# State products moved behind the out projection, and a weight ring of nine places, in a layer on eight cores

## The chip, the cores and the metric

The kernel runs on the 8 cores of one Trainium2 chip. Each core has a matrix engine (TensorE, PE in the profile), a vector engine (VectorE, DVE), an activation engine (ScalarE, ACT), a slower general one (GpSimd, POOL) and SyncE (SP), which here only issues transfers. They work in parallel on a shared on-chip memory (SBUF) and pass semaphores to each other; products land in 8 banks of a second memory (PSUM, `PS` in the code). Seven cores share the prompt, one has the sample; all run the same program and none waits for another. The metric is the device time of the slowest core in microseconds (us), as the median of several runs.

## The reference

One layer for 512 new frames and 64 frames of a running stream, model width 1024. All data are 32-bit floats.

```python
def swiglu_half(x, pre_g, w_gate, w_up, w_down, post_g):
    h = rms_norm(x, pre_g)
    u = jax.nn.silu(h @ w_gate) * (h @ w_up)
    return x + 0.5 * rms_norm(u @ w_down, post_g)
...
    # mlstm_chunk
    w_state = jnp.exp(b[..., -1] + m - m_new)
    w_row = jnp.exp(b[..., -1:] - b + ig - m_new[..., None])
    C_new = w_state[..., None, None] * C + jnp.einsum('bhs,bshv,bshk->bhvk', w_row, v, k)
    n_new = w_state[..., None] * n + jnp.einsum('bhs,bshk->bhk', w_row, k)
...
    # run_layer
    x = swiglu_half(x, *ff1)
    mo, proj = mixer_projections(rms_norm(x, mix_pre_g), ...)
    h_m, attn, new_state = token_mix(proj)
    h_m = rms_norm(h_m, m_head_g) * jax.nn.sigmoid(mo)
    merged = jnp.concatenate([h_m, attn], axis=-1)
    x = x + rms_norm(merged @ w_out, mix_post_g)
    x = swiglu_half(x, *ff2)
```

The new states `C_new` and `n_new` are outputs. Nothing else in the layer reads them.

## The kernel before

Each core computes the first feed-forward and the keys and values for up to 512 frames, and from there on only its own 74 rows (`OWN`): attention scores in 5 groups of 128 rows (8 heads of 74 frames), four mLSTM heads, the out projection, the second feed-forward. Weights come as 32-bit values and are split on the chip into a high part (by ACT, `split_hi`, line 1191) and a low part (by DVE, `split_lo`, line 1196); each product is then three passes of PE (`passes`). Five split buffers (`NSPLIT`) stand between the splits and PE: a split waits until PE has used the chunk five before (`w_used`).

From the out projection on, weights are loaded in blocks of 1 MB, two chunks each: 4 blocks for the out projection, 22 for gate and up, 11 for down, 37 in all. SyncE issues them in order (`stream_sp`, line 1177) into a ring of 7 places. The places are parts of the on-chip memory that earlier steps give up, so the first load into each waits for such a step: the sixth (load 5, place `KW`) for the state products (`m["st_T"]`), and load 6 stands behind it in the queue. A later load waits until DVE has split the place's last block (`w_lo`).

The order on every engine is written out by hand. On PE the end of the mixer is: scores of the groups, `turned(g)` (the transposes of group g's probabilities, L1546), the transposes of the head results (L1584), `states()` (L1567: 16 products `KW` by `VT` into banks 0 and 1), `turned(3)`, `turned(4)`, and the out projection (L1634) with the products of probabilities and latents (L1605) in its midst. These write banks 0, 1, 4 and 5 and therefore wait for `m["st"]`, the state update on DVE (L2123), which reads the state products. DVE scales each group's probabilities (L2067) ahead of its transposes and copies them out behind (L2074).

Behind the out projection PE has nothing to do until the new residual is there: ACT sums squares, DVE scales and adds (L2154), PE transposes the residual (L1645), DVE applies the gain (L2165), ACT and DVE split it into high and low (L2168), and the gate and up products (L1672) begin. `keep_busy(bank, n)` (L444) fills the gaps with n products of constants that nobody reads.

Of the kernel before, what the change touches and what calls it, by code (L numbers as in the profile page):

```python
# [16 lines left out]
KD = D // P  # L17
# [5 lines left out]
TILES = T // P  # L23
# [136 lines left out]
def build(nc, a, outs):  # L160
    (o_y, o_kv, o_kr, o_C, o_m) = outs
    ctx = ExitStack()
    with ctx:
        def sem(name):
            return ctx.enter_context(nc.semaphore(name))
# [109 lines left out]
        for i in range(NRAW):  # L275
# [71 lines left out]
        QNOPE = r_uf("QNOPE", [OWN, AH, NOPE])  # L347
        QROPE = r_uf("QROPE", [OWN, AH, ROPE])
        r_sq = Region(rb_at, work_end)
        QRM = r_sq("QRM", [QKM, AO])  # L350
# [21 lines left out]
        RING = [place(f"RING{i}", [P, 2, D], offset=at) for i, at in enumerate(  # L372
            (raw_at, raw2_at, kf_at, past_at, ktt_at, kw_at, vt_at))]
        R_RAW0, R_RAW2, R_KF, R_PAST, R_KTT, R_KW, R_VT = range(len(RING))

# [30 lines left out]
        raw_in = [sem(f"raw_in{i}") for i in range(NRAW)]  # L406
        ring_in = [sem(f"ring_in{i}") for i in range(len(RING))]
        w_hi, w_lo, w_used = sem("w_hi"), sem("w_lo"), sem("w_used")
# [731 lines left out]
        def raw_slot(c):  # L1140
            if c >= NMIX:
                b = (c - NMIX) // 2
                return RING[b % len(RING)][:, (c - NMIX) % 2]
            return RAW[c % NRAW][:, 0:chunk_width(c)]

        def stream_sp(sp):
            sp.wait_ge(ff["used"], nth_product(GJOB[JF - 1], P3))
            for c, (name, i) in enumerate(CHUNK_OF):
                if c >= NRAW:
                    sp.wait_ge(w_lo, c - NRAW + 1)  # L1150
                elif c == 2:

                    raw_freed(sp, ff, NJ - 1 if NJ % 2 else NJ - 2)
                elif c == NEARLY:
                    sp.wait_ge(ff["used"], PRODUCTS)
                sp.dma_start(raw_slot(c), a["w_" + name][i]).then_inc(raw_in[c % NRAW], 16)

            def last_split(*slots):
                return max(c for c in range(NMIX) if c % NRAW in slots) + 1


            for b in range(len(TAIL) // 2):
                if b in (R_RAW0, R_RAW2):
                    sp.wait_ge(w_lo, last_split(*((0, 1) if b == R_RAW0 else (2, 3))))
                elif b == R_KF:
                    sp.wait_ge(m["s_T"], 1)
                    sp.wait_ge(m["vk_T"], 2 * TILES - 1)
                elif b == R_PAST:
                    sp.wait_ge(w_used, NMIX)
                elif b == R_KTT:  # L1170
                    sp.wait_ge(m["kw"], 1)
                elif b == R_KW:
                    sp.wait_ge(m["st_T"], 1)
                elif b >= len(RING):
                    sp.wait_ge(w_lo, NMIX + 2 * (b - len(RING)) + 2)
                name, i = TAIL[2 * b]
                sp.dma_start(RING[b % len(RING)][:], a["w_" + name][i // 2]).then_inc(ring_in[b % len(RING)], 16)

        def raw_ready(eng, c):
            if c >= NMIX:  # L1180
                b = (c - NMIX) // 2
                eng.wait_ge(ring_in[b % len(RING)], 16 * (b // len(RING) + 1))
            else:
                eng.wait_ge(raw_in[c % NRAW], 16 * (c // NRAW + 1))
# [168 lines left out]
        def mix_pe(pe):  # L1353
# [207 lines left out]

            def states():
                pe.wait_ge(m["kw"], 1)
                pe.wait_ge(m["os"], 1)
                for h in range(MH):
                    for t in range(TILES):
                        last = nc.tensor.matmul(PS[:, h // 3, h % 3 * VP:(h % 3 + 1) * VP], KW[:, t * MH + h, :], VT[:, t, h, :],  # L1567
                                                start=t == 0, stop=t == TILES - 1)
                last.then_inc(m["st_T"], 1)

            scores(0)
# [13 lines left out]
            last.then_inc(m["mt_T"], 1)  # L1585
            states()
            turned(3)
# [12 lines left out]
            pe.wait_ge(m["exp"], len(GROUPS))  # L1600
            pe.wait_ge(m["st"], 1)
            for k in range(KC):
# [25 lines left out]
        def token_products(pe, c, x_hi, x_lo, k, last_k, halves=(0, 1)):  # L1628

            chunk_ready(pe, c)  # L1630
            for b in halves:
# [5 lines left out]
                if b == 1:  # L1637
                    last.then_inc(w_used, 1)

        def ffn2_pe(pe):  # L1640
            keep_busy(0, 6)
            for b in range(2):
# [4 lines left out]
                last.then_inc(o["x2_T"], 1)  # L1647
            keep_busy(0, 3)

# [10 lines left out]
            for g in range(NBLOCK):  # L1660
                if g >= 2:
                    pe.wait_ge(o["ug"], g - 1)
                for i in range(BLOCK_CHUNKS):
# [3 lines left out]
                    for j in range(2):  # L1667
                        k = 2 * i + j
                        if g == 0 and k % (KD // 2) == 0:
                            pe.wait_ge(o["h2_lo"], 1 + k // (KD // 2))  # L1670
                        for s, (w, x) in enumerate(passes(hi[:, j], lo[:, j], H2_HI[:, k], H2_LO[:, k])):
                            last = nc.tensor.matmul(PS[0:OWN, g % 2, :], x, w, start=k == 0 and s == 0, stop=k == KD - 1 and s == 2)  # L1672
                    last.then_inc(w_used, 1)
# [196 lines left out]
        def ffn2_act(act):  # L1870
# [19 lines left out]
            for g in range(NBLOCK):  # L1890
# [10 lines left out]
                if g >= 2:  # L1901
                    act.wait_ge(o["ug"], g - 1)
                nc.scalar.activation(SG[:, g % 2], PS[0:OWN, g % 2, 0:GB], ACT.Silu, scale=X2_INV).then_inc(o["silu"], 1)
            for c in range(D0 + BLOCK_CHUNKS, D0 + BLOCK_CHUNKS + 2):
# [13 lines left out]
        def mix_dve(dve):  # L1918
# [200 lines left out]

            dve.wait_ge(m["st_T"], 1)  # L2120
            for h in range(MH):
                w = CARRY[:, (h + 1) * OWN - 1:(h + 1) * OWN]
                last = V.scalar_tensor_tensor(out=CN[:, h], in0=C0T[:, h], scalar=w,  # L2123
                                              in1=PS[:, h // 3, h % 3 * VP:(h % 3 + 1) * VP], op0=ALU.mult, op1=ALU.add)
            last.then_inc(m["st"], 1)
            for c in range(NMIX + 3, NMIX + 6):
# [30 lines left out]
        def ffn2_dve(dve):  # L2157
# [8 lines left out]
            for b, ks in enumerate(TILE_HALVES):  # L2166
                dve.wait_ge(o["h2_hi"], b + 1)
                V.tensor_tensor(H2_LO[:, ks], H2[:, ks], H2_HI[:, ks].bitcast(F32), ALU.subtract).then_inc(o["h2_lo"], 1)  # L2168
            split_lo(dve, G0 + 3)
            dve.wait_ge(o["sq"], 3)  # L2170
# [10 lines left out]
            for g in range(NBLOCK):  # L2181
# [10 lines left out]
                if g >= 2:  # L2192
                    dve.wait_ge(o["u_T"], g - 1)
                V.scalar_tensor_tensor(out=U2[:, g % 2], in0=PS[0:OWN, g % 2, GB:2 * GB], scalar=X2_INV, in1=SG[:, g % 2],
                                       op0=ALU.mult, op1=ALU.mult).then_inc(o["ug"], 1)
# [8 lines left out]
        def mix_pool(pool):  # L2204
# [225 lines left out]
```

## Time and profile before

| | us |
|---|---|
| median of 3 runs | 625.25 (624.8 to 626.48) |
| profiled execution | 625.67 |
| span of its slowest core (3), first to last instruction | 623.6 |
| the other cores' spans | 618.1 (core 7) to 623.2 (core 2) |
| busy on core 3: PE, DVE, ACT | 605.2 (97%), 514.3 (82%), 380.7 (61%) |
| chain that ended last, by engine | PE 87%, DVE 5%, DMA 3%, ACT 3% |
| mean granted clock of PE | 0.990 on core 3, 0.996 on core 7 |
| read from memory on core 3 | 92.65 MB, 150 GB/s over the span |

The profiled execution took 2.07 us more than the span of its slowest core. A span is cut into 40 slices of 15.6 us; the mixer's last part lies in slices 29 to 34, the second feed-forward in 34 to 40. The granted clock is a share of 2.4 GHz; 0.50 is the lower of its two levels, 1.2 GHz. "Idle before" in square brackets names how long the engine had waited and for whom.

### The profile page before, as it was taken

To read this page: it belongs to the slowest core of one execution; us is meant where nothing else is said; L and a number is where in the kernel's file an instruction comes from. 1 tells how busy PE (TensorE), PEld (TensorE's weight loads), DVE (VectorE), ACT (ScalarE), POOL (GpSimd) and SP (SyncE) were. 2 spreads that over 40 slices of the span, in tenths; PEclk is the share of its full clock that TensorE was granted. 3 is DMA by queue.
4 is the path that set the end of the run, shared out by engine and by line. 5 is a ranking of instruction groups with operands and counts; after the bars stand their busy time and mean duration, and the time that the engine had idled before them with its cause. 6 is when DMAs were issued, how large, how long until landed. Compare 5 with 4: busy or idle time off the path is not lost.

```text
span 623.6 us, 10945 instructions; the slowest of 8 cores (618.1 to 623.6 us)
## 1 busy us (share of the span) xinstructions
PE 605.2 (97%) x4150; PEld 531.1 (85%) x4150; DVE 514.3 (82%) x729; ACT 380.7 (61%) x679; POOL 19.4 (3%) x40
## 2 busy tenths in 40 slices
PE   5999999999999999999999999999999899999996
PEld 4899999999999999999989999886786576666663
DVE  2699999889999999899999989678515748999995
ACT  3467666666756555566655656487433747887874
POOL 4000000000000000000000001200002000000000
PEclk9899999999999999999999999999999899999999
DMA  7342422443342324343427430649406097999990
GB/s 215 91 119 69 136 74 79 123 131 99 106 118 86 119 86 136 85 120 84 119 69 222 170 111 30 208 146 264 173 1 219 3 299 239 300 337 344 348 326 21
DMA packets 68666, 94.00 MB, mean 151 GB/s; under 512 B 2680, under 2 KB 59059, under 8 KB 63752
## 3 DMA queue, kind: packets, MB, share of 16 engines
q1 hardware_dynamic: 67168, 90.37, 46.4%
q0 software_dynamic: 1264, 2.88, 1.7%
q8 instruction: 33, 0.54, 0.3%
q14 instruction: 17, 0.14, 0.1%
q10 hardware_dynamic: 184, 0.06, 0.0%
HBM read 92.65 MB, written 0.65 MB: 150 GB/s over the span
## 4 chain that ended last, share of the span: by engine, by line
PE 87%; DVE 5%; DMA 3%; ACT 3%; issue 1%; SPq 0%; DVEq 0%; ACTq 0%
PE PS L553 48%; PE PS L1672 10%; PE PS L1634 6%; PE PS L1455 4%; PE PS L1386 4%; PE PS L599 3%; DMA X<-in_x_cols 2%; PE PS L1339 2%; PE PS L421 2%; PE PS L1605 1%; DMA RAW<-in_w_mo 1%; PE PS L1534 1%; PE PS L1567 1%; PE PS L1324 1%; ACT W_HI L1191 1%
## 5 line engine op out<-in xcount | busy, mean ns | idle before, releaser
L553 PE MATMUL PS<-HHI,WQ_HI 128*128 128x256 f32 x560 | 158.5, 283 | 0.0
L553 PE MATMUL PS<-HLO,WQ_HI 128*128 128x256 f32 x560 | 158.5, 283 | 0.0
L553 PE MATMUL PS<-HHI,WQ_LO 128*128 128x256 f32 x560 | 158.5, 283 | 0.0
L655 ACT ACTIVATE WQ_HI<-SB 128x512 fp32r<-128x512 f32 (+1 forms) x128 | 78.4, 613 | 53.3 <-DVE SB L704 31.2
L553 PEld LDWEIGHTS PS<-HHI,WQ_HI 128*128 128x128 f32 x560 | 107.5, 192 | 0.0
L553 PEld LDWEIGHTS PS<-HLO,WQ_HI 128*128 128x128 f32 x560 | 107.5, 192 | 0.0
L553 PEld LDWEIGHTS PS<-HHI,WQ_LO 128*128 128x128 f32 x560 | 107.5, 192 | 0.0
L1196 DVE TENSOR_TENSOR W_LO<-RING,W_HI 128x1024 fp32r<-128x1024 f32 x74 | 87.9, 1218 | 9.9 <-ACT W_HI L1191 9.0
L553 PE MATMUL PS<-UHI,WQ_HI 128*128 128x256 f32 x308 | 87.8, 285 | 1.1 <-DVE ULO L777 0.5
L553 PE MATMUL PS<-ULO,WQ_HI 128*128 128x256 f32 x308 | 87.1, 283 | 0.0
L553 PE MATMUL PS<-UHI,WQ_LO 128*128 128x256 f32 x308 | 87.1, 283 | 0.0
L1191 ACT ACTIVATE W_HI<-RING 128x1024 fp32r<-128x1024 f32 x74 | 75.7, 1054 | 5.9 <-PE PS L1634 5.8
L553 PEld LDWEIGHTS PS<-UHI,WQ_HI 128*128 128x128 f32 x308 | 59.0, 192 | 2.7 <-issue 2.4
L655 ACT ACTIVATE WQ_HI<-RAWP 128x512 fp32r<-128x512 f32 (+1 forms) x96 | 58.1, 606 | 4.6 <-PE PS L553 3.2
L553 PEld LDWEIGHTS PS<-ULO,WQ_HI 128*128 128x128 f32 x308 | 59.1, 192 | 0.0
L553 PEld LDWEIGHTS PS<-UHI,WQ_LO 128*128 128x128 f32 x308 | 59.1, 192 | 0.0
L637 ACT ACTIVATE SNS<-PS 128x256 f32<-128x256 f32 x64 | 24.7, 385 | 47.3 <-PE PS L553 47.2
L690 DVE TENSOR_TENSOR WQ_LO<-SB,WQ_HI 128x1024 fp32r<-128x1024 f32 (+1 forms) x32 | 38.1, 1190 | 11.6 <-ACT WQ_HI L655 11.5
L709 DVE TENSOR_TENSOR SB<-SB,RAWP 128x512 f32<-128x512 f32 (+1 forms) x64 | 42.9, 670 | 0.6
L674 DVE TENSOR_TENSOR WQ_LO<-RAWP,WQ_HI 128x1024 fp32r<-128x1024 f32 (+1 forms) x32 | 38.0, 1186 | 0.8 <-ACT WQ_HI L655 0.7
L704 DVE TENSOR_TENSOR SB<-RAWP 128x1024 f32<-128x1024 f32 (+1 forms) x32 | 37.9, 1185 | 0.0
L683 DVE TENSOR_TENSOR WQ_LO<-SB,WQ_HI 128x1024 fp32r<-128x1024 f32 (+1 forms) x32 | 37.9, 1185 | 0.0
(367 smaller groups left out, 1172.8 us busy)
## 6 DMA issues: line engine op xcount, KB each, us to landing
RING<-in_w_gu SPq DMA_DIRECT2D x22, 1024.0 KB, 9.6
RAWP<-in_w_ff_gate SPq DMA_DIRECT2D x22, 512.0 KB, 5.6
RAWP<-in_w_ff_up SPq DMA_DIRECT2D x22, 512.0 KB, 6.8
RING<-in_w_dn SPq DMA_DIRECT2D x11, 1024.0 KB, 12.9
RAWP<-in_w_ff_down SPq DMA_DIRECT2D x8, 1024.0 KB, 6.6
RING<-in_w_out SPq DMA_DIRECT2D x4, 1024.0 KB, 7.4
RAWP<-in_w_ff_down SPq DMA_DIRECT2D x4, 768.0 KB, 5.5
X<-in_x_cols SPq DMA_DIRECT2D x4, 512.0 KB, 7.9
```

The costliest lines, as they stand in the source:

```text
L553: last = nc.tensor.matmul(PS[:, bank, 0:HT], w, h, start=i in (P1, P7, P2) and k == 0 and s == 0, stop=k == n - 1 and s == 2, skip_group_c ...
L655: nc.scalar.activation(wide(WQ_HI[:, i], n), src, ACT.Copy).then_inc(f["w_hi"], 1)
L674: nc.vector.tensor_tensor(wides(WQ_LO[:, P2:P4 + 1:2], n), quarter[:, at_[A12]:4:at_[A22] - at_[A12]], wides(WQ_HI[:, P2:P4 + 1:2], n).bit ...
L683: nc.vector.tensor_tensor(wides(WQ_LO[:, P7:P6 + 1], n), wides(SB[:, 0:3:2], n), wides(WQ_HI[:, P7:P6 + 1], n).bitcast(F32), ALU.subtract) ...
L690: nc.vector.tensor_tensor(wides(WQ_LO[:, P5:P3 + 1:2], n), wides(SB[:, 1:4:2], n), wides(WQ_HI[:, P5:P3 + 1:2], n).bitcast(F32), ALU.subtr ...
L704: nc.vector.tensor_tensor(wides(SB[:, 0:2], n), quarter[:, 0:4:3], quarter[:, at_[A21]:at_[A21] + 1].to_broadcast([P, 2, n, P]), ALU.add). ...
L709: nc.vector.tensor_tensor(wide(SB[:, s + 1], n), wide(SB[:, s], n), quarter[:, at_[(A11, A12)[s - 1]]], ALU.add).then_inc(f["s_done"], 1)
L1191: nc.scalar.activation(W_HI[c % NSPLIT][:, 0:n], raw_slot(c), ACT.Copy).then_inc(w_hi, 1)
L1196: nc.vector.tensor_tensor(W_LO[c % NSPLIT][:, 0:n], raw_slot(c), W_HI[c % NSPLIT][:, 0:n].bitcast(F32), ALU.subtract).then_inc(w_lo, 1)
L1386: last = nc.tensor.matmul(PS[:, 4 + h % 2, :], w, x, start=k == 0 and i == 0, stop=k == KD - 1 and i == 2)
L1634: last = nc.tensor.matmul(PS[0:OWN, 6 + b, :], x, w[:, cols], start=k == 0 and i == 0, stop=k == last_k and i == 2)
L1672: last = nc.tensor.matmul(PS[0:OWN, g % 2, :], x, w, start=k == 0 and s == 0, stop=k == KD - 1 and s == 2)
```

## The change

- `states()` leaves the mixer and runs behind the out projection in the place of the six filler products. It still writes banks 0 and 1.
- The products of probabilities and latents wait for `m["os"]` (ACT's copy of the head outputs out of banks 0 and 1) in place of `m["st"]`.
- The state update on DVE moves from the mixer to behind the low halves of the second feed-forward's activations. The gate and up products go to banks 4 and 5, and the three remaining fillers to bank 3.
- The store of the states is queued on GpSimd behind the load of `FF2_POST`.
- The ring has 9 places. `KW` and `VT`, which the state products read, come last and take their first blocks as loads 14 and 15; until then the ring turns over 7 places, of which `ROPE` and `ROWS` are new. Load 5 waits for the last scores, the head outputs and three small stores, load 6 for the normalised heads.

```diff
@@ ring
-            (raw_at, raw2_at, kf_at, past_at, ktt_at, kw_at, vt_at))]
-        R_RAW0, R_RAW2, R_KF, R_PAST, R_KTT, R_KW, R_VT = range(len(RING))
+            (raw_at, raw2_at, kf_at, past_at, ktt_at, rope_at, rows_at + 4096, kw_at, vt_at))]
+        R_RAW0, R_RAW2, R_KF, R_PAST, R_KTT, R_ROPE, R_ROWS, R_KW, R_VT = range(len(RING))
+        early, blocks = R_KW, len(TAIL) // 2
+        RING_SLOT = [(b % early if b < 2 * early else (b - 2 * early + R_KW) % len(RING)) for b in range(blocks)]
+        RING_TURN = [RING_SLOT[:b].count(RING_SLOT[b]) for b in range(blocks)]
...
@@ def stream_sp(sp):
-            for b in range(len(TAIL) // 2):
+            for b, (slot, turn_) in enumerate(zip(RING_SLOT, RING_TURN)):
+                if turn_:
+                    last_use = max(e for e in range(b) if RING_SLOT[e] == slot)
+                    sp.wait_ge(w_lo, NMIX + 2 * last_use + 2)
...
-                elif b == R_KW:
+                elif slot == R_ROPE:
+                    sp.wait_ge(m["sc"], len(GROUPS))
+                    sp.wait_ge(m["o_T"], 1)
+                    sp.wait_ge(o["stored"], 3 * 16)
+                elif slot == R_ROWS:
+                    sp.wait_ge(m["hn"], 1)
+                else:
                     sp.wait_ge(m["st_T"], 1)
-                elif b >= len(RING):
-                    sp.wait_ge(w_lo, NMIX + 2 * (b - len(RING)) + 2)
...
@@ def mix_pe(pe):
             last.then_inc(m["mt_T"], 1)
-            states()
             turned(3)
             turned(4)
...
-            pe.wait_ge(m["st"], 1)
+            pe.wait_ge(m["os"], 1)
             for k in range(KC):
...
@@ behind mix_pe
+        def states(pe):
+            pe.wait_ge(m["kw"], 1)
+            pe.wait_ge(m["oc_a"], 1)
+            pe.wait_ge(m["oc_d"], 1)
+            for h in range(MH):
+                for t in range(TILES):
+                    last = nc.tensor.matmul(PS[:, h // 3, h % 3 * VP:(h % 3 + 1) * VP], KW[:, t * MH + h, :], VT[:, t, h, :],
+                                            start=t == 0, stop=t == TILES - 1)
+            last.then_inc(m["st_T"], 1)
+
         def ffn2_pe(pe):
-            keep_busy(0, 6)
+            states(pe)
...
-            keep_busy(0, 3)
+            keep_busy(3, 3)
...
-                            last = nc.tensor.matmul(PS[0:OWN, g % 2, :], x, w, start=k == 0 and s == 0, stop=k == KD - 1 and s == 2)
+                            last = nc.tensor.matmul(PS[0:OWN, 4 + g % 2, :], x, w, start=k == 0 and s == 0, stop=k == KD - 1 and s == 2)
...
@@ def ffn2_dve(dve):   (the same four instructions leave mix_dve, where they stood behind turned_out(4))
                 V.tensor_tensor(H2_LO[:, ks], H2[:, ks], H2_HI[:, ks].bitcast(F32), ALU.subtract).then_inc(o["h2_lo"], 1)
+                if b == 1:
+                    dve.wait_ge(m["st_T"], 1)
+                    for h in range(MH):
+                        w = CARRY[:, (h + 1) * OWN - 1:(h + 1) * OWN]
+                        last = V.scalar_tensor_tensor(out=CN[:, h], in0=C0T[:, h], scalar=w,
+                                                      in1=PS[:, h // 3, h % 3 * VP:(h % 3 + 1) * VP], op0=ALU.mult, op1=ALU.add)
+                    last.then_inc(m["st"], 1)
             split_lo(dve, G0 + 3)
...
@@ def mix_pool(pool):
+            pool.wait_ge(m["p_T"], len(GROUPS))
+            pool.dma_start(FF2_POST[:], a["ff2_post_rows"]).then_inc(gains_in, 16)
             pool.wait_ge(m["st"], 1)
             pool.dma_start(o_C, CN[:]).then_inc(o["stored"], 16)
-            pool.wait_ge(m["p_T"], len(GROUPS))
-            pool.dma_start(FF2_POST[:], a["ff2_post_rows"]).then_inc(gains_in, 16)
```

On PE in the mixer, before, from the last scores' transposes to the out projection (`KW`, `VT` are the state products' operands, `PROB` the probabilities, `MT_HI` the merged rows):

```order
L1546 MATMUL PS<-FILL,PROB 128x128 x4
L1584 MATMUL PS<-FILL,MERGED 128x74 x4
L1567 MATMUL PS<-VT,KW 128x130 x16
L1546 MATMUL PS<-FILL,PROB 128x128 x4
L1546 MATMUL PS<-FILL,PROB 128x80 x4
L1634 MATMUL PS<-W_HI_105,MT_HI 74x512
```

And now; the state products are gone from between the transposes of the heads and those of groups 3 and 4:

```order
L1563 MATMUL PS<-FILL,PROB 128x128 x4
L1592 MATMUL PS<-FILL,MERGED 128x74 x4
L1563 MATMUL PS<-FILL,PROB 128x128 x4
L1563 MATMUL PS<-FILL,PROB 128x80 x4
L1641 MATMUL PS<-W_HI_105,MT_HI 74x512
```

On PE at the end of the out projection, before (`X_149` is the new residual, L444 the filler):

```order
L1634 MATMUL PS<-W_HI_109,MT_HI 74x512
L1634 MATMUL PS<-W_HI_109,MT_LO 74x512
L1634 MATMUL PS<-W_LO_110,MT_HI 74x512
L444 MATMUL PS<-FILL 128x256 x6
L1645 MATMUL PS<-FILL,X_149 128x74 x8
L444 MATMUL PS<-FILL 128x256 x3
L1672 MATMUL PS<-W_HI_111,H_HI 74x512
```

And now; the state products stand where the six fillers stood:

```order
L1641 MATMUL PS<-W_HI_109,MT_HI 74x512
L1641 MATMUL PS<-W_HI_109,MT_LO 74x512
L1641 MATMUL PS<-W_LO_110,MT_HI 74x512
L1654 MATMUL PS<-VT,KW 128x130 x16
L1663 MATMUL PS<-FILL,X_149 128x74 x8
L449 MATMUL PS<-FILL 128x256 x3
L1690 MATMUL PS<-W_HI_111,H_HI 74x512
```

On SyncE from load 4 on, before, with what each load waits for (`RING_180` is the ring's first place):

```order
L1177 DMA RING_184<-in_w_gu 128x2048 [waits m_kw]
L1177 DMA RING_185<-in_w_gu 128x2048 [waits m_st_T]
L1177 DMA RING_186<-in_w_gu 128x2048
L1177 DMA RING_180<-in_w_gu 128x2048 [waits w_lo]
L1177 DMA RING_181<-in_w_gu 128x2048 [waits w_lo]
L1177 DMA RING_182<-in_w_gu 128x2048 [waits w_lo]
L1177 DMA RING_183<-in_w_gu 128x2048 [waits w_lo]
L1177 DMA RING_184<-in_w_gu 128x2048 [waits w_lo]
L1177 DMA RING_185<-in_w_gu 128x2048 [waits w_lo]
L1177 DMA RING_186<-in_w_gu 128x2048 [waits w_lo]
L1177 DMA RING_180<-in_w_gu 128x2048 [waits w_lo]
L1177 DMA RING_181<-in_w_gu 128x2048 [waits w_lo]
```

And now; loads 5 and 6 have other waits, and the two late places take loads 14 and 15 without a wait for a split:

```order
L1189 DMA RING_184<-in_w_gu 128x2048 [waits m_kw]
L1189 DMA RING_185<-in_w_gu 128x2048 [waits out_stored,m_o_T,m_sc]
L1189 DMA RING_186<-in_w_gu 128x2048 [waits m_hn]
L1189 DMA RING_180<-in_w_gu 128x2048 [waits w_lo]
L1189 DMA RING_181<-in_w_gu 128x2048 [waits w_lo]
L1189 DMA RING_182<-in_w_gu 128x2048 [waits w_lo]
L1189 DMA RING_183<-in_w_gu 128x2048 [waits w_lo]
L1189 DMA RING_184<-in_w_gu 128x2048 [waits w_lo]
L1189 DMA RING_185<-in_w_gu 128x2048 [waits w_lo]
L1189 DMA RING_186<-in_w_gu 128x2048 [waits w_lo]
L1189 DMA RING_187<-in_w_gu 128x2048 [waits m_st_T]
L1189 DMA RING_188<-in_w_gu 128x2048 [waits m_st_T]
```

## Rows read from the trace of the kernel before

**Rows 1.** The page, the span in 40 equal slices: GB/s.

```profile
GB/s 215 91 119 69 136 74 79 123 131 99 106 118 86 119 86 136 85 120 84 119 69 222 170 111 30 208 146 264 173 1 219 3 299 239 300 337 344 348 326 21
```

**Rows 2.** Stretches, core 3: us, busy PE, PEld, DVE, ACT, POOL, PEclk, DMA, GB/s.

```profile
485.00:495.00 10.00, 8.38 (x34) 4.97 (x34) 7.46 (x19) 9.34 (x24) 0.00 (x0) 0.86 0.01 2
...
585.00:605.00 20.00, 20.00 (x91) 12.31 (x89) 18.72 (x19) 16.05 (x18) 0.00 (x0) 1.00 1.01 347
```

**Rows 3.** ACT's splits from 596 to 613 us, and its waits.

```profile
L1191 ACT ACTIVATE W_HI<-RING x12: 1061/1062/1064, 595.9 to 611.1; 128x1024 fp32r<-128x1024 f32 x12
...
  PE PS L1634: 3.8, 12
```

**Rows 4.** Ring loads that SyncE issued from 590 to 596 us.

```profile
L1177 SPq DMA_DIRECT2D RING<-in_w_dn x2: 328/328/328, 592.2 to 594.7; - x2
...
DMA to landing us min/median/max: 14.4/14.4/14.5
```

**Rows 5.** Line 1672 on PE, the second feed-forward's first products.

```profile
L1672 PE MATMUL PS<-W_LO,H_HI x88: 387/392/400, 525.2 to 586.8; 128*74 128x512 f32 x88
```

**Rows 6.** Timeline of PE, core 3: start, us, engine, line, operation, idle before.

```profile
491.94 0.57 PE L1584 MATMUL PS<-FILL,MERGED 74*128 74x74 f32 x4 [1.62 <-ACT PROB L1795]
492.30 5.36 PE L1567 MATMUL PS<-VT,KW 128*128 128x130 f32 x32
497.50 0.88 PE L1546 MATMUL PS<-FILL,PROB 128*128 128x128 f32 x8
498.17 0.44 PE L1634 MATMUL PS<-W_HI,MT_HI 128*74 128x512 f32 x1
```

**Rows 7.** Timeline of PE, core 7.

```profile
488.26 3.78 PE L1567 MATMUL PS<-VT,KW 128*128 128x130 f32 x32
...
492.55 0.43 PE L1634 MATMUL PS<-W_HI,MT_HI 128*74 128x512 f32 x1
```

**Rows 8.** Timeline of PE, core 2.

```profile
490.50 6.60 PE L1567 MATMUL PS<-VT,KW 128*128 128x130 f32 x32
```

**Rows 9.** Stretches on core 3, columns as before.

```profile
490.00:492.10 2.10, 0.48 (x6) 0.27 (x5) 1.51 (x4) 2.09 (x4) 0.00 (x0) 1.00 0.00 0
492.10:495.50 3.40, 3.40 (x19) 3.40 (x19) 2.90 (x10) 3.36 (x9) 0.00 (x0) 0.50 0.02 5
```

**Rows 10.** Stretches on core 2.

```profile
492.90:496.30 3.40, 3.40 (x18) 3.40 (x17) 1.62 (x3) 0.60 (x1) 0.00 (x0) 0.50 0.00 0
```

**Rows 11.** Stretches on core 7.

```profile
488.00:492.00 4.00, 4.00 (x38) 4.00 (x39) 3.46 (x11) 3.50 (x9) 0.00 (x0) 1.00 0.02 4
```

**Rows 12.** Timeline of DVE, core 3, around the state products.

```profile
493.02 0.41 DVE L2074 COPY PT<-PS 128x256 f32<-128x256 f32 x1
...
494.90 0.48 DVE L2067 TENSOR_SCALAR PROB<-PROB,TOTAL 80x512 f32<-80x512 f32 x1
...
498.70 1.12 DVE L2123 SCALAR_TENSOR_TENSOR CN<-C0T,CARRY,PS 128x130 f32<-128x130 f32 x4
```

**Rows 13.** Timeline of PE, core 3, from the out projection's end.

```profile
519.91 2.75 PE L444 MATMUL PS<-FILL 128*128 128x256 f32 x12
522.50 0.43 PE L1645 MATMUL PS<-FILL,X 74*128 74x74 f32 x4
523.12 0.47 PE L1645 MATMUL PS<-FILL,X 74*128 74x74 f32 x4 [0.19 <-DVE X L2154]
...
524.62 0.55 PE L1672 MATMUL PS<-W_HI,H_HI 128*74 128x512 f32 x1
```

**Rows 14.** Timeline of DVE, core 3, same place.

```profile
522.99 0.45 DVE L2165 TENSOR_TENSOR H<-PS,GCOLS 128x296 f32<-128x296 f32 x1
...
524.02 1.07 DVE L2168 TENSOR_TENSOR H_LO<-H,H_HI 128x296 fp32r<-128x296 f32 x2
525.57 1.23 DVE L1196 TENSOR_TENSOR W_LO<-RING,W_HI 128x1024 fp32r<-128x1024 f32 x1 [0.48 <-ACT W_HI L1191]
```

**Rows 15.** Ring loads that SyncE issued from 497 to 504 us.

```profile
L1177 SPq DMA_DIRECT2D RING<-in_w_gu x5: 327/328/431, 497.7 to 503.3; - x5
```

More of the change, by code:

```diff
@@ L348, in build @@
         QROPE = r_uf("QROPE", [OWN, AH, ROPE])
+        rope_at = work_end - 8192
         r_sq = Region(rb_at, work_end)
@@ L372, in build @@
         RING = [place(f"RING{i}", [P, 2, D], offset=at) for i, at in enumerate(
-            (raw_at, raw2_at, kf_at, past_at, ktt_at, kw_at, vt_at))]
-        R_RAW0, R_RAW2, R_KF, R_PAST, R_KTT, R_KW, R_VT = range(len(RING))
+            (raw_at, raw2_at, kf_at, past_at, ktt_at, rope_at, rows_at + 4096, kw_at, vt_at))]
[3 more added lines that the diff above has]
+        RING_TURN = [RING_SLOT[:b].count(RING_SLOT[b]) for b in range(blocks)]
+        assert rope_at + 8192 <= work_end and rows_at + 4096 + 8192 <= merged_at
         PS = ctx.enter_context(nc.psum_tensor("PS", [P, 8, 512], F32))
@@ L406, in build @@
         raw_in = [sem(f"raw_in{i}") for i in range(NRAW)]
-        ring_in = [sem(f"ring_in{i}") for i in range(len(RING))]
+        ring_in = [sem(f"ring_in{i}") for i in range(len(RING) - 2)] + ff["raw"]
         w_hi, w_lo, w_used = sem("w_hi"), sem("w_lo"), sem("w_used")
@@ L1142, in raw_slot @@
                 b = (c - NMIX) // 2
-                return RING[b % len(RING)][:, (c - NMIX) % 2]
+                return RING[RING_SLOT[b]][:, (c - NMIX) % 2]
             return RAW[c % NRAW][:, 0:chunk_width(c)]
@@ L1159, in last_split, with ring_base @@
                 return max(c for c in range(NMIX) if c % NRAW in slots) + 1
-            for b in range(len(TAIL) // 2):
-                if b in (R_RAW0, R_RAW2):
-                    sp.wait_ge(w_lo, last_split(*((0, 1) if b == R_RAW0 else (2, 3))))
-                elif b == R_KF:
+            for b, (slot, turn_) in enumerate(zip(RING_SLOT, RING_TURN)):
+                if turn_:
+                    last_use = max(e for e in range(b) if RING_SLOT[e] == slot)
+                    sp.wait_ge(w_lo, NMIX + 2 * last_use + 2)
+                elif slot in (R_RAW0, R_RAW2):
+                    sp.wait_ge(w_lo, last_split(*((0, 1) if slot == R_RAW0 else (2, 3))))
+                elif slot == R_KF:
                     sp.wait_ge(m["s_T"], 1)
                     sp.wait_ge(m["vk_T"], 2 * TILES - 1)
-                elif b == R_PAST:
+                elif slot == R_PAST:
                     sp.wait_ge(w_used, NMIX)
-                elif b == R_KTT:
+                elif slot == R_KTT:
                     sp.wait_ge(m["kw"], 1)
-                elif b == R_KW:
+                elif slot == R_ROPE:
[5 more added lines that the diff above has]
+                else:
                     sp.wait_ge(m["st_T"], 1)
-                elif b >= len(RING):
-                    sp.wait_ge(w_lo, NMIX + 2 * (b - len(RING)) + 2)
                 name, i = TAIL[2 * b]
-                sp.dma_start(RING[b % len(RING)][:], a["w_" + name][i // 2]).then_inc(ring_in[b % len(RING)], 16)
+                sp.dma_start(RING[slot][:], a["w_" + name][i // 2]).then_inc(ring_in[slot], 16)
+        def ring_base(i):
+            return landed(NJ - 1 - (NJ - 1 - i + R_KW) % 2) if i >= R_KW else 0
         def raw_ready(eng, c):
@@ L1181, in raw_ready @@
                 b = (c - NMIX) // 2
-                eng.wait_ge(ring_in[b % len(RING)], 16 * (b // len(RING) + 1))
+                slot = RING_SLOT[b]
+                eng.wait_ge(ring_in[slot], ring_base(slot) + 16 * (RING_TURN[b] + 1))
             else:
@@ L1560, in head_outputs @@
                 last.then_inc(m["o_T"], 1)
[L1562 to L1569, printed above, removed]
             scores(0)
@@ L1902, in ffn2_act @@
                     act.wait_ge(o["ug"], g - 1)
-                nc.scalar.activation(SG[:, g % 2], PS[0:OWN, g % 2, 0:GB], ACT.Silu, scale=X2_INV).then_inc(o["silu"], 1)
+                nc.scalar.activation(SG[:, g % 2], PS[0:OWN, 4 + g % 2, 0:GB], ACT.Silu, scale=X2_INV).then_inc(o["silu"], 1)
             for c in range(D0 + BLOCK_CHUNKS, D0 + BLOCK_CHUNKS + 2):
@@ L2118, in mix_dve @@
             turned_out(4)
[L2120 to L2125, printed above, removed]
             for c in range(NMIX + 3, NMIX + 6):
@@ L2193, in ffn2_dve @@
                     dve.wait_ge(o["u_T"], g - 1)
-                V.scalar_tensor_tensor(out=U2[:, g % 2], in0=PS[0:OWN, g % 2, GB:2 * GB], scalar=X2_INV, in1=SG[:, g % 2],
+                V.scalar_tensor_tensor(out=U2[:, g % 2], in0=PS[0:OWN, 4 + g % 2, GB:2 * GB], scalar=X2_INV, in1=SG[:, g % 2],
                                        op0=ALU.mult, op1=ALU.mult).then_inc(o["ug"], 1)
```

## The prediction

> **What bounds the kernel now.** I read the views from the coarse to the fine. The 40 slices come first [rows 1]: the reader sees weights flowing at 340 GB/s and over only in the last sixth of the span, and two slices just before it (the 30th and 32nd) with 1 and 3 GB/s. So in the token mixer the queues stand still, and in the second feed-forward they are full. The stretches say the same and add the engines [rows 2]: from 485 to 495 us DMA is at 0.01 and PE misses 1.6 of 10 us with a granted clock of 0.86; from 585 to 605 us DMA is at its ceiling with 347 GB/s, and PE is busy all the time. Which of the two is late there? The waits of ACT ahead of its splits decide it [rows 3]: before each of the last 12 splits it sat idle for 0.3 us (3.8 / 12), each time until PE had freed a split buffer, never until a block had landed. PE sets the end. But it is close: the last block is issued at 594.7 and lands 14.4 us later [rows 4], at 609.1, and its first split starts one step of (611.1 - 595.9) / 11 = 1.4 us ahead of the last one at 611.1 [rows 3], at 609.7. PE's pace in this stretch: 88 products of one kind, four to a block of 1 MB, lie between 525.2 and 586.8 [rows 5], and 61.6 us / 21.75 steps of a block is 2.83 us; at 347 GB/s a block of 1.049 MB takes 3.02 us. The transfers are slower than PE and live on their lead. So every microsecond that PE gains or loses ahead of 524 us appears at the end, as long as that lead holds, and the work is to follow PE through the two places that the change touches.
>
> **The mixer without the state products.** On core 3, the slowest, PE waits 1.62 us for an exponential, transposes the four head results at 491.94, and runs the state products from 492.30 to 497.50, the last two groups' transposes, and the out projection from 498.17 [rows 6]. The state products are gone there, and what was hidden under them comes to light. The transposes of group 3 need the copy out of group 2, which DVE ends at 493.02 + 0.41 = 493.4; those of group 4 need the scaled probabilities, which end at 494.90 + 0.48 = 495.4 [rows 12]. Neither waits for the state products. With 0.1 us for the semaphore, group 4 starts at 495.5, which is 3.2 after 492.30. Its four transposes are half of a row that took 0.88 [rows 6], so the out projection starts 3.6 after 492.30 at full clock, at 495.9 in place of 498.17: a gain of 2.3 us, of which only the part above the wait is work taken away.
>
> That is with PE at full clock, and it was not. In the 3.4 us from 492.1 to 495.5 the granted clock was 0.50, so 1.2 GHz, right behind the wait of 1.62 us (1.00 before) [rows 9]; core 7 kept 1.00 [rows 11], did the same state products in 3.78 us, and reached the out projection 4.29 after their start [rows 7], where core 3 needed 5.87. One fall of the clock costs 1.6 us. Core 2 started the products at 490.50 and took 6.60 us [rows 8], 2.8 us more; its clock was at 0.50 even from 492.9 to 496.3, with PE busy throughout [rows 10]. With the change PE does next to nothing between 492.4 and 495.5 (one group of transposes). On core 3 the clock rose after a stretch in which PE had been busy all the time, and on core 2, which idled shortly before, it took longer. So I expect the low clock to last through the idle part, for free, and then through the first microseconds of the out projection, at the same price as before or at core 2's. Price: at least 1.6, at most 3.4 (low for 6.8 us, all of it work), and nothing if the clock were back by 495.5. I take 2.2, halfway between the rows of core 3 and core 2. The out projection then starts and gains speed as if it had begun at 492.30 + 3.6 + 2.2, 0.1 us earlier than before. **Term one: -0.1 us; ends -2.3 and +1.1.**
>
> The rest of the mixer hides. The products of probabilities and latents used to wait for the state update on DVE (498.70 + 1.12 = 499.8 [rows 12]) to free their banks; they now wait for the copy of the head outputs, done long before. DVE and ACT lose 1.1 us of work in the mixer and wait for PE there anyway. If that cover is gone, nothing is lost, since work only left.
>
> **The state products behind the out projection.** Before, PE had filler here: it ended the out projection at 519.91, ran six filler products until 522.50, transposed the first half of the new residual, waited 0.19 us for the second, transposed it at 523.12, and started the gate and up products at 524.62 [rows 13]. The fillers stopped just as the result was ready, so they cost nothing. The state products take 3.7 us at full clock (3.78 with the last one's drain [rows 7]) in place of 2.6 us of filler, and PE runs in order, so the transposes queued behind them wait too. First half: from 2.6 to 3.7 after the end of the out projection, and the second directly after. DVE's gain product started at 522.99, the moment the first transposes ended, and the low half at 524.02; PE's first product came at 524.62 [rows 13, 14]. This chain has no slack, so it moves by 3.7 - 2.6 = 1.1, of which I take 1.0, as the 3.7 is rounded up. The second half had waited to 523.12; it loses 0.8 and stays behind the first. The three fillers after the transposes take 1.3 us and end before the low half does. **Term two: +1.0 us** (ends +0.7, if only the second half's loss of 0.8 counted, and +1.7, if a low clock lengthened the products by some part of the 1.6 us that it cost in [rows 6]; PE has no gap here, so I do not expect that).
>
> The four state updates on DVE, 1.12 us, now stand between the low halves of the activations and the split of the fourth gate and up chunk. DVE sat idle 0.48 us there for ACT's half of that split, which started at 525.57 and ended at 526.80 [rows 14]. It comes about 0.6 us later. PE needs that chunk after three others of 6 products, 3 x 2.83 / 2 = 4.2 us after 524.62, at 528.9: 2 us of cover, of which 0.6 are used. If the cover were gone it would cost these 0.6 us once. The moved banks (4 and 5 in place of 0 and 1) cost nothing: the first product into bank 4 already waits for data made from it. The gain rows that the queue of GpSimd now loads ahead of the store of the states come some microseconds earlier, and are wanted at 520; the store now waits for the update at about 526 and has until 620.
>
> **The ring.** Loads 5 and 6 stop waiting for the state products and wait for the last scores and the normalised heads, both done when PE began to wait at 490.3 (491.94 - 1.62 [rows 6]); SyncE issued five loads from 497.7 to 503.3 [rows 15], and the first three of them now leave about 7 us earlier, into the empty stretch of [rows 2]. Loads 14 and 15 go to the two late places and leave with load 13, some 3 and 6 us early, and each later one two blocks early. All of it widens the lead of the transfers and nothing waits for it [rows 3]: **term three: 0.** From the other side: nothing could be lost either, as the loads come in the same order and earlier.
>
> Here the Trainium skill speaks against hoping for more. Its page HBM Reference (Specifications) gives each core about 358 GB/s when both cores of a memory domain stream. The trace's 347 GB/s is within 3% of it. By that figure a block takes 2.93 us, still more than PE's 2.83, so depth moves transfers and does not speed them; an estimate by the page would let the last block land some 2 us earlier than by the row, and the sum stays as it is.
>
> **Sum.** Span 623.6 - 0.1 + 1.0 = 624.5. The profiled execution took 625.67, 2.07 more than its span, so 626.6 for such an execution. The median of the runs is 0.42 below it. **Forecast: 626.2 us, no change that can be told** (0.3%, about 1.9 us, is what a measurement of this kernel can tell from none).
>
> **The rivals.**
> *The clock stays low (slower).* Core 2 is the case for it: PE worked and the clock stayed at 0.50 for a second 3.4 us. If all 6.8 us fall on work, 3.4 us are lost: out projection 7.0 after 492.30 in place of 5.87, +1.1, and +1.0 from term two: +2.1, 627.4. It needs one core of eight, as the slowest counts; against it, the cores that are late by their start (2 and 3) must be the ones. It decides from a low clock of about 6 us of work on. Longer, in two pieces, it would reach 628.
> *The clock costs nothing (faster).* The low part falls on the 3 us of idle and is over when group 4 comes: -2.3 + 1.0 = -1.3, 624.0. For it: a low stretch of 3.4 us on core 3, and an idle part nearly as long. Against it: on core 2 idle time went with a longer one.
> *The transfers set the end already (faster).* The last one lands 0.6 us ahead of its use [rows 3, 4]. A block takes 0.19 us longer to arrive than to be used, which over 20 blocks eats 3.8 us of lead. If runs without the profiler have 3 us of waits from it in the tail, two more blocks of lead take them out: 623.2. Against it: 12 of 12 waits were PE's.
>
> **How the numbers follow.** Forecast 0.5; clock stays low 0.22 (about 0.17 of it past 627.1); clock free 0.15; transfers 0.08; an effect I do not see 0.05, to either side. The ends of terms one and two add to -1.6 and +2.8 where the forecast has +0.9, which is 623.7 to 628.1, and that is the range. Faster by over 0.3% only by the third rival, or an unseen effect: 0.1. Slower by over 0.3%: 0.2. Within: 0.7.
>
> **What would show it.** Right: PE idle in two pieces, about 1.1 and 1 to 1.5 us, between the head transposes and group 4's, granted clock 0.50 into the out projection; the state products right behind it, 3.7 us, and the first gate and up product 5.7 us after its end in place of 4.7; ACT still waiting for PE before the last splits, with landings 2 to 3 us ahead of them. Wrong: a first product at 4.7 (term two), the out projection at full clock (term one), or ACT waiting for a block.

## The result, and the profile after

| | before | changed |
|---|---|---|
| median, 20 runs each | 625.39 us | 626.1 us (624.63 to 627.74) |
| ratio | | 1.0018, 95% interval 1.001 to 1.0026 |
| span of the slowest core | 623.6 (core 3) | 624.0 (core 1) |
| spans of the eight cores | 618.1 to 623.6 | 619.5 to 624.0 |

The change made the kernel 0.7 (medians) to 1.1 us (ratio) slower, clear of noise and below 0.3%. Three of the 20 runs of the kernel before fell into a slower state of the chip and took 645 to 658 us; ratios and spans leave such runs out, medians do not.

The timeline of PE on core 1, the slowest after the change, in the mixer (it answers to [rows 6]):

```profile
491.04 0.45 PE L1592 MATMUL PS<-FILL,MERGED 74*128 74x74 f32 x4 [1.62 <-ACT PROB L1813]
492.69 0.63 PE L1563 MATMUL PS<-FILL,PROB 128*128 128x128 f32 x4 [1.20 <-DVE PT L2092]
494.54 0.80 PE L1563 MATMUL PS<-FILL,PROB 80*128 80x80 f32 x4 [1.23 <-DVE PROB L2085]
495.07 0.69 PE L1641 MATMUL PS<-W_HI,MT_HI 128*74 128x512 f32 x1
495.56 0.63 PE L1641 MATMUL PS<-W_HI,MT_LO 128*74 128x512 f32 x1
...
498.97 3.27 PE L1612 MATMUL PS<-PT,CT 128*128 128x296 f32 x9
```

The reader is to see two new waits, 1.20 and 1.23 us, where the state products were, and out products that start 0.43 us apart (0.23 us before). The stretches of the same core give the clock (columns as in [rows 2]; it answers to [rows 9]):

```profile
490.00:493.90 3.90, 1.07 (x8) 0.75 (x8) 2.85 (x10) 3.89 (x12) 0.00 (x0) 1.00 0.70 237
493.90:500.70 6.80, 6.16 (x17) 4.12 (x18) 5.74 (x9) 4.58 (x7) 0.52 (x1) 0.50 0.99 308
500.70:504.00 3.30, 3.30 (x14) 2.53 (x14) 0.00 (x0) 0.14 (x1) 0.00 (x0) 1.00 0.97 283
```

PE worked 1.07 of 3.90 us, then had 0.50 for 6.8 us, 6.16 of them on work. Behind the out projection, on PE (answers to [rows 13]) and DVE ([rows 14]):

```profile
519.25 0.40 PE L1641 MATMUL PS<-W_LO,MT_HI 128*74 128x512 f32 x1
519.48 3.73 PE L1654 MATMUL PS<-VT,KW 128*128 128x130 f32 x32
523.05 0.68 PE L1663 MATMUL PS<-FILL,X 74*128 74x74 f32 x8
523.57 1.50 PE L449 MATMUL PS<-FILL 128*128 128x256 f32 x6
525.11 0.42 PE L1690 MATMUL PS<-W_HI,H_HI 128*74 128x512 f32 x1
525.37 0.39 PE L1690 MATMUL PS<-W_HI,H_LO 128*74 128x512 f32 x1
```

```profile
523.51 0.84 DVE L2177 TENSOR_TENSOR H<-PS,GCOLS 128x296 f32<-128x296 f32 x2 [0.88 <-PE PS L1663]
524.50 0.85 DVE L2180 TENSOR_TENSOR H_LO<-H,H_HI 128x296 fp32r<-128x296 f32 x2
525.26 1.13 DVE L2185 SCALAR_TENSOR_TENSOR CN<-C0T,CARRY,PS 128x130 f32<-128x130 f32 x4
```

The transposes start right behind the state products, and DVE, for which PE waited 0.19 us before [rows 13], now waits 0.88 us for them. At the end of the kernel ACT still waits for PE ahead of its splits (core 1; it answers to [rows 3]):

```profile
L1208 ACT ACTIVATE W_HI<-RING x12: 1060/1062/1068, 596.3 to 611.5; 128x1024 fp32r<-128x1024 f32 x12
...
  PE PS L1641: 3.8, 12
```

Core against core, PE's timeline splits into stretches that come out alike on all cores to about 0.1 us unless the clock differs. I read the starts of the head transposes (A), the first and the last out product (B, C), and the second gate and up product and the last down product (D, E) on each core. Means over the eight cores of one profiled execution for each kernel, in us (the experiments of the lower rows follow below):

| kernel | A to B | B to C | C to D | D to E | A to E |
|---|---|---|---|---|---|
| before | 6.16 | 21.52 | 5.33 | 92.59 | 125.60 |
| changed | 4.03 | 23.23 | 6.12 | 92.56 | 125.94 |
| ring_only | 6.02 | 21.53 | 5.33 | 92.60 | 125.48 |
| ring7 | 4.03 | 23.12 | 6.12 | 92.56 | 125.83 |
| no_states | 4.03 | 23.03 | 5.33 | 92.62 | 125.01 |
| fill_before | 4.55 | 21.53 | 5.33 | 92.60 | 124.01 |
| fill3_before | 4.58 | 21.52 | 5.33 | 92.61 | 124.04 |
| fill_after | 5.30 | 21.53 | 6.12 | 92.56 | 125.51 |
| fill3_after | 3.79 | 21.52 | 6.12 | 92.56 | 123.99 |
| spread | 3.79 | 22.02 | 5.33 | 92.59 | 123.73 |
| spread2 | 3.79 | 21.52 | 5.33 | 92.60 | 123.24 |

So in these two executions the change takes 2.13 us out of A to B, and gives back 1.71 in the out projection (the low clock, as fill3_after will show) and 0.79 behind it. With D to E 0.03 shorter that is +0.34 on the mean core.

### The profile page after: what moved, and what is told of

It is laid out like the page before. It is cut to its first block, busy times and chain, and to the rows that moved or that the text cites. A ratio compares the mean times of both kernels' runs of the same rounds, so it can differ in the third digit from the quotient of the medians.

```text
span 624.0 us, 10922 instructions; the slowest of 8 cores (619.5 to 624.0 us)
## 1 busy us (share of the span) xinstructions
PE 601.9 (96%) x4138; PEld 527.9 (85%) x4138; DVE 513.6 (82%) x729; ACT 380.4 (61%) x679; POOL 19.4 (3%) x40
## 4 chain that ended last, share of the span: by engine, by line
PE 88%; DVE 5%; ACT 3%; DMA 2%; issue 1%; SPq 0%; DVEq 0%; ACTq 0%
PE PS L558 48%; PE PS L1690 10%; PE PS L1641 7%; PE PS L1472 4%; PE PS L1403 4%; PE PS L604 3%; PE PS L1341 3%; DMA X<-in_x_cols 2%; PE PS L426 2%; PE PS L1612 1%; PE PS L1356 1%; PE PS L1551 1%; PE PS L1575 1%; PE PS L1654 1%; PE PS L1499 1%
```

## The experiments

### The ring alone

```diff
+ ring of nine places, its waits and semaphores as in the change; loads 14 and 15 wait for m["st_T"]
  states() and the update on DVE: where they stood before; pe.wait_ge(m["st"], 1) as before
```

> The ring of nine places alone; the state products and their update stand where they stood before. Theory (the ring only widens the lead of the transfers, PE sets the end): 625.3 us, ratio 1.000 within 0.001, ACT still waits for PE ahead of the last splits. Rival (transfers set the end in runs without the profiler): 624.3 us or less, ratio 0.998 or less.

Measured: ratio 1.0006 (0.9995 to 1.0017), median 625.38. ACT's waits on its slowest core:

```profile
L1208 ACT ACTIVATE W_HI<-RING x12: 1062/1065/1072, 595.1 to 610.3; 128x1024 fp32r<-128x1024 f32 x12
...
  PE PS L1648: 3.8, 12
```

All 12 waits are PE's, as before. The ring by itself is worth nothing that can be measured. (In this run, and in the later ones on the changed kernel that update the states in the mixer, the store of the states also signals a semaphore of its own, so that load 5 waits for the three small stores alone.)

### The ring's late places

```diff
-            (raw_at, raw2_at, kf_at, past_at, ktt_at, rope_at, rows_at + 4096, kw_at, vt_at))]
+            (raw_at, raw2_at, kf_at, past_at, ktt_at, rope_at, rows_at + 4096))]
-        RING_SLOT = [(b % early if b < 2 * early else (b - 2 * early + R_KW) % len(RING)) for b in range(blocks)]
+        RING_SLOT = [b % len(RING) for b in range(blocks)]
```

> The changed kernel with the ring kept at its seven early places; the two late places are not used. Theory (PE sets the end, the late places only widen the lead): as the changed kernel, 626.1 us, ratio 1.0018 within 0.001. Rival (the late places pay for part of the change in runs without the profiler): 627 us or more, ratio 1.003 or more.

Measured: 1.0012 (1.0002 to 1.0023), median 626.33. As the change to within the intervals.

### Fillers in the waits of the mixer, first at the wrong length

```diff
             turned(2)
+            pe.wait_ge(m["os"], 1)
+            keep_busy(0, 7)
             pe.wait_ge(m["hm"], 1)
```

> The kernel before with seven filler products in the 1.6 us in which PE waits for the exponential ahead of the head transposes. Theory (that wait lets PE's clock fall, and the fall costs 1.6 us): granted clock 1.00 from 485 to 500 us, state products in 3.8 us on every core, 623.7 us, ratio 0.9974. Rival (the clock falls whatever PE does there, or the cost lies elsewhere): low clock as before, 625.3 us or 0.1 more for the fillers.

> The changed kernel with filler products in the three gaps of PE in the mixer (7 ahead of the head transposes, 5 ahead of each of the last two groups' transposes). Theory (all of the changed kernel's 6.8 us at low clock fall on the out projection and cost 3.4 us): clock 1.00, 3.2 us faster than the changed kernel, 622.9 us, ratio 0.996. If only the low clock's part of it is saved because a fall follows later: 624.5. Rival (the clock does not matter): 626.1 us.

Measured: fill_before 1.0000 (0.9989 to 1.0012), fill_after (which has keep_busy(0, 5) ahead of `turned(3)` and of `turned(4)` too) 1.0019 (1.0009 to 1.0029). By times alone the rival had won. The timeline of fill_before on core 3 says why not:

```profile
490.09 3.19 PE L444 MATMUL PS<-FILL 128*128 128x256 f32 x14
493.12 0.42 PE L1586 MATMUL PS<-FILL,MERGED 74*128 74x74 f32 x4
493.38 3.78 PE L1567 MATMUL PS<-VT,KW 128*128 128x130 f32 x32
```

A filler is two rows of PE, not one: seven took 3.03 us for a wait of 1.62, and held the head transposes up by 1.4 us. The state products took 3.78 us at full clock, 1.6 less than the 5.36 of [rows 6]. One nearly cancels the other. I had misread the row of [rows 13] that shows six fillers as x12.

### Fillers that fit

The same edit with 3 fillers in the kernel before, and 3, 2 and 2 in the changed one.

> The kernel before with three fillers in the 1.62 us gap ahead of the head transposes: a filler is two rows of PE and takes 0.43 us (14 rows took 3.03 us in fill_before, 1.4 us longer than the gap), so three take 1.3 us and hold nothing up. Theory: clock 1.00, head transposes at their old time, state products 3.6 us: 1.6 us faster than before, 623.7 us, ratio 0.9974. Rival (what fill_before showed is that the clock is worth nothing): 625.3 us.

> The changed kernel with 3, 2 and 2 fillers (1.3, 0.9, 0.9 us) in its three gaps of 1.6, 1.2 and 1.2 us. Theory (the low clock of 6.8 us, all of it on work, costs 3.4 us): clock 1.00, 622.8 us, ratio 0.996. Rival (the low clock costs nothing here): 626.1 us. If the fillers keep the clock up in part only: between the two.

Measured: fill3_before 0.9983 (0.9973 to 0.9992), fill3_after 0.9975 (0.9965 to 0.9986). In fill3_before the wait shrinks to 0.33 us, and the granted clock stays at 1.00 on every core:

```profile
488.77 1.46 PE L444 MATMUL PS<-FILL 128*128 128x256 f32 x6
490.56 0.45 PE L1586 MATMUL PS<-FILL,MERGED 74*128 74x74 f32 x4 [0.33 <-ACT PROB L1797]
490.85 3.78 PE L1567 MATMUL PS<-VT,KW 128*128 128x130 f32 x32
```

The stretch A to B is 1.58 us shorter than before, the 1.6 us of the theory, yet the time fell by 0.0017 x 625 = 1.1 us. In fill3_after the clock stayed at 1.00 too, and B to C is back at 21.52: the 1.71 us were the clock's. It is 1.95 us shorter than the changed kernel from A to E, and 0.0043 x 625 = 2.7 us in time. The profiled executions and the times do not move alike here; I come back to it.

### The price of the place behind the out projection

```diff
         def ffn2_pe(pe):
-            states(pe)
+            pe.sem_inc(m["st_T"], 1)
+            keep_busy(0, 6)
```

> The changed kernel without the state products (the state output is not computed; its update runs on what the banks hold), with six fillers in their place behind the out projection. It prices the second term: theory 0.8 to 1.0 us faster than the changed kernel, 625.2 us, ratio 1.000 against before, first gate and up product 4.9 us after the last out product starts. Rival (the second feed-forward's start is bound by DVE and ACT, not by the products' place): 626.1 us.

This kernel leaves the sixteen state products out, so its new states are not computed and only its time is read. Measured: 0.9992 (0.9982 to 1.0003), median 625.25. C to D falls from 6.12 to 5.33, so the place costs 0.79 us; the mixer's part stays as in the changed kernel, to 0.2 us of low clock. In time it is 0.0026 x 625 = 1.6 us, with about 0.8 us of uncertainty to either side.

### The state products in the waits

```diff
             turned(2)
+            state(pe, 0)
+            state(pe, 1)
             pe.wait_ge(m["hm"], 1)
...
             last.then_inc(m["mt_T"], 1)
+            state(pe, 2)
             turned(3)
+            state(pe, 3)
             turned(4)
...
         def ffn2_pe(pe):
-            states(pe)
+            keep_busy(0, 6)
```

`state(pe, h)` is the four products of head h. The update on DVE is back in the mixer, and its wait `m["st"]` too. spread_ring_before is the same order on PE, built on the kernel before, with its ring of seven places.

> The ring of nine places, and the state products themselves in the gaps: two heads ahead of the head transposes, one ahead of each of the last two groups' transposes; the six fillers are back behind the out projection, and the update is back in the mixer. Theory (the gaps are free time, and work in them keeps the clock up): clock 1.00, out projection 4.2 us after the head transposes start in place of 6.2, nothing added behind it: 623.2 us, ratio 0.9966. Rival (a head's products, 0.95 us, hold up the transposes behind them and nothing is won): 625 us or more.

> The state products in the three gaps as in spread, but with the ring of seven places of the kernel before. It prices the ring where PE is 2 us earlier. Theory (the lead of the transfers, 0.4 to 1.5 us at the end, just holds): as spread to within 0.5 us, 623.2 to 623.7 us, ratio 0.9967 to 0.9975. Rival (without the deeper ring the transfers set the end and give the gain back): 624.5 us or more, ACT waiting for landed blocks ahead of the last splits.

Measured: spread 0.9967 (0.9954 to 0.998), spread_ring_before 0.9986 (0.9975 to 0.9996), on different chips. In their profiles the stretches of PE are alike. Two cores of spread_ring_before (1 and 4) show that the lead of the transfers is used up; ACT's waits on core 4:

```profile
  DMA RING<-in_w_dn: 2.1, 3
  PE PS L1637: 1.6, 5
```

PE did not wait for it even there (D to E 92.60). So the difference asked for a second look, side by side.

> The kernel of spread once more, on the same chip as spread_ring_before_again. Theory that the ring is worth nothing: both ratios alike, 0.9975 within 0.001. Rival that the two earlier ratios (0.9967 and 0.9986) tell a gain of the ring of 1.2 us: this one lower by 0.0019 again.

> The kernel of spread_ring_before once more, beside spread_again. Theory: the two alike within 0.001. Rival: 0.0019 above spread_again, and blocks that land with no lead ahead of the last splits on several cores.

Measured: 0.9969 (0.9959 to 0.998) and 0.997 (0.9959 to 0.9982). The first difference was scatter. Even with PE 2 us earlier the deeper ring is worth nothing that can be measured. It does buy lead there: the last block landed 2.1 and 1.6 us ahead of its first split with nine places (spread, spread_again, means over the cores), 1.0 and 0.8 with seven. PE had no use for it.

### The waits filled to their length

```diff
-            state(pe, 0)
-            state(pe, 1)
+            state(pe, 0, 7)
...
-            state(pe, 2)
+            state(pe, 7, 12)
             turned(3)
-            state(pe, 3)
+            state(pe, 12, 16)
...
             normed(4)
-            split_lo(dve, NMIX + 2)
+            (the four updates of the states, which stood behind turned_out(4))
             turned_out(3)
             turned_out(4)
+            split_lo(dve, NMIX + 2)
```

> As spread, with the sixteen state products cut 7, 5 and 4 to the lengths of the gaps (1.6, 1.1, 0.9 us), and the update on DVE ahead of the last copies and of the split of the third chunk, so that the products of probabilities and latents do not wait for it. Theory: out projection 21.5 us in place of 22.0, first out product 3.8 us after the head transposes, ratio 0.0008 below spread_again, about 622.8 us. Rival (the update now holds the copies up): as spread or slower.

Measured: 0.9957 (0.9943 to 0.9971), median 622.59: the fastest of all, 2.7 us below before, though its interval (six runs) overlaps that of spread. B to C, 22.02 in spread, is back at 21.52. PE on core 4:

```profile
490.14 1.73 PE L1585 MATMUL PS<-VT,KW 128*128 128x130 f32 x14
491.92 0.45 PE L1604 MATMUL PS<-FILL,MERGED 74*128 74x74 f32 x4
492.21 1.33 PE L1585 MATMUL PS<-VT,KW 128*128 128x130 f32 x10
493.57 0.63 PE L1563 MATMUL PS<-FILL,PROB 128*128 128x128 f32 x4
494.03 1.06 PE L1585 MATMUL PS<-VT,KW 128*128 128x130 f32 x8
495.42 0.50 PE L1563 MATMUL PS<-FILL,PROB 80*128 80x80 f32 x4 [0.33 <-DVE PROB L2088]
495.71 0.44 PE L1655 MATMUL PS<-W_HI,MT_HI 128*74 128x512 f32 x1
```

The sixteen products, 32 rows, fill the waits, and 0.33 us of idle time is left of 4.05.

## Why the prediction was right, and where it was not

The forecast of 626.2 stands beside 626.1, but in the profiled executions both terms were smaller than forecast and the match of the sum is partly luck: -0.42 and +0.79 make +0.37, where I had -0.1 and +1.0. "No change that can be told" was too coarse: some 20 runs of each kernel told 0.18% from none.

**The waits that came to light.** Predicted: out projection 3.6 us after the state products' old start, which is 3.9 to 4.0 after A at full clock. Measured: A to B is 4.03 on all eight cores, at either clock, since the transposes are short beside the waits around them. Right.

**The low clock.** Predicted: a price of 2.2 us, between 1.6 and 3.4. Measured: B to C grew by 1.71 on the mean core, 1.14 on the luckiest and 2.66 on core 1, the slowest. On core 3, whose rows the sum was built on, it was 1.14, below my lower bound. With 1.71 the first term is 6.16 + 21.52 - 4.03 - 23.23 = 0.42 us won, where I had 0.1. All eight cores had 0.50 for 6.8 us, where before it was 3.4 on six, 6.8 on one (core 2) and never on core 7. So the clock stayed low as long as on core 2, but only about half of that met work (1.71 of 3.4 us lost). The idle part took some of it for free: on core 3 the low clock began at 491.7, ahead of the waits, and only from 495.6 on did it meet work.

**Behind the out projection.** Predicted 1.0; C to D grew by 0.79. The term that was mis-sized is the chain's end. The low halves start 524.50 - 519.25 = 5.25 after C, before it was 524.02 - 519.68 = 4.34: 0.9 later, nearly as worked out. But before the change the first gate and up product, although it started at 524.62, was followed by the second only 0.39 us later, and now 0.26 later. It ran into the fillers, whose row starts at 523.43 and ends 1.51 later, at 524.94; after the change they end at 525.07, and the first product starts at 525.11. I had taken the start of the first for the start of the stretch.

**The ring.** The price of nothing was right, in three comparisons (ring_only, ring7, and the pair with the state products in the waits). The reason given was wrong in one step: that every load leaves earlier and widens the lead up to the end. The stretches of before (core 3, first fence) and of the changed kernel (core 1, second) show where the earlier loads went:

```profile
495.00:505.00 10.00, 10.00 (x57) 8.15 (x57) 6.62 (x11) 4.54 (x7) 1.10 (x2) 0.97 0.53 170
505.00:515.00 10.00, 9.91 (x68) 7.31 (x67) 3.62 (x6) 3.51 (x6) 0.00 (x0) 1.00 1.01 309
515.00:525.00 10.00, 9.81 (x50) 7.06 (x48) 8.84 (x14) 5.81 (x11) 0.00 (x0) 1.00 0.92 315
```

```profile
495.00:505.00 10.00, 10.00 (x33) 6.95 (x32) 4.67 (x6) 3.79 (x5) 0.52 (x1) 0.71 0.99 313
505.00:515.00 10.00, 9.92 (x68) 7.22 (x68) 4.05 (x6) 3.94 (x6) 0.00 (x0) 1.00 0.29 123
515.00:525.00 10.00, 10.00 (x67) 7.86 (x65) 8.15 (x14) 5.05 (x11) 0.00 (x0) 1.00 0.56 212
```

The traffic moved forward and left a hole behind it, since loads 10 to 13 wait for the same splits as before. From 530 us on the queues are nearly full in both kernels (DMA at 0.97 and 0.98 of its time from 530 to 545), and most of what a load gains by leaving earlier it loses in the queue: 18.7 us for the last ones [rows 4 had 14.4]:

```profile
L1189 SPq DMA_DIRECT2D RING<-in_w_dn x2: 328/328/328, 586.9 to 589.9; - x2
...
DMA to landing us min/median/max: 18.5/18.7/19.0
```

I had predicted landings 2 to 3 us ahead of the last block's split. Over the eight cores they are 1.4 us ahead on average, and were 1.3 before. On cores 5 and 6 it is 0.1 us, and there one of the last waits is for a block, a sign that I had named as a wrong one (core 5):

```profile
  PE PS L1641: 3.2, 10
  DMA RING<-in_w_dn: 0.6, 1
```

PE did not feel it: D to E is 92.58 and 92.56 on these two.

The Trainium skill's page HBM Reference (Specifications) gives about 358 GB/s to each of two streaming cores of a domain, and here it was a better guide than my step. On core 1 the changed kernel moved 345 GB/s from 545 to 585 us and 361 from 585 to 605, a little over that share; on the four other cores whose queues were full up to 605 it moved 346 to 350 there, and on such cores of the kernel before it was 344 to 349. So depth moved the rate on one core at most.

**The rivals.** "The clock stays low" came true in its duration on all eight cores, and in its price on core 1 for the most part: 6.16 us of work at 0.50, 2.66 us lost of the 3.4. "The clock costs nothing" did not come true (fill3_after), nor did "the transfers set the end" (12 of 12 waits for PE on core 1, D to E unchanged).

**What stays open.** The mean core lost 0.34 us from A to E, while the time rose by 0.7 (medians) to 1.1 (ratio). The slowest core decides the time, and in the profiled execution it had the largest price, 2.66 us. But that is the smaller part of it. The span of every core is on record for each execution: on the mean core it is 621.9 us over the 20 of the changed kernel and 621.0 over 84 of the kernel before (recorded beside the experiments, on three chips), on the slowest 624.2 and 623.1. So the mean core lost about 0.9 us over many executions, and the two profiled ones understate it. fill3_before says which of them was not typical: its mean core's span is 1.0 us below that of the kernel before on the same chip, not 1.58, so the profiled execution of the kernel before, in which seven of eight cores fell to 0.50, was dearer than the average. With the 0.79 behind the out projection, the same on all cores, an estimate of the first term over many executions is 0.9 - 0.8 = +0.1 us (slower), nearer to the forecast of -0.1 than the -0.42 of the profiles. How often a core's clock fell in the mixer in the executions whose trace was not kept is not shown.

## What to carry to other kernels

Work that hides a wait is not free to move: ask what waited under it, and price both ends of the move. If a matrix engine has waits of a microsecond on its path, fill them with the work that has no deadline, cut to the length of each wait, and count a filler's rows before choosing how many. A deeper ring bought up to about 1 us of lead here and no time, as the queues were nearly full when its places came into use and PE set the end. And one profiled execution is a sample: where the clock falls on some cores and not on others, compare the spans of many executions before a difference of half a microsecond is explained.

## What the runs showed of the hardware

In the kernel before, a wait of 1.62 us had the lower clock begin in it or right behind it on seven of eight cores; in fill3_before one of 0.33 us, in the same place and behind fillers, on none. A stretch with 1.07 us of work in 3.9 us was followed by 6.8 us at 0.50. The clock is low near the start of the program too. In spread, core 5 (first fence) reached the head transposes at 492.87, core 0 (second fence) at 487.99:

```profile
13.20:23.40 10.20, 6.83 (x28) 6.47 (x29) 2.10 (x3) 2.36 (x4) 0.00 (x0) 0.50 0.63 172
```

```profile
13.50:16.90 3.40, 3.40 (x15) 3.22 (x15) 0.18 (x1) 0.51 (x2) 0.00 (x0) 0.50 0.99 257
16.90:23.40 6.50, 4.88 (x35) 4.32 (x35) 5.62 (x8) 3.98 (x6) 0.00 (x0) 1.00 0.29 81
```

The low clock lasted 10.2 us on the one and 3.4 on the other. But it is not what sets most of the 4.9 us between them. The first products that need the input are those of its squares, and PE began them on core 5 at 16.57, on core 0 at 12.78:

```profile
16.57 3.73 PE L426 MATMUL PS<-FILL,SQ 128*128 128x96 f32 x16 [7.04 <-ACT SQ L1122]
12.78 3.10 PE L426 MATMUL PS<-FILL,SQ 128*128 128x96 f32 x16 [3.11 <-ACT SQ L1122]
```

ACT in turn had waited for the last load of the input, 3.99 us on core 5 and 0.86 on core 0. These 3.8 us of the 4.9 are there before the first of these products runs; from the first product on weights (26.00 and 21.16) to the head transposes the two cores take the same time, 466.87 and 466.83 us. So in this pair the landing of the input sets most of the spread, and the low clock at most the remaining 1.1 us.
